# Second layer of a two-layer decoder trunk: norm sums on four column tiles, statistics in PSUM, and another order of gates, layer norm and loads

### What is the reference?

```python
def conv_branch(proj, dw_w, dw_b, ln_g, ln_b):         # layer 1; BRANCH_WIDTH = 1536
    u, g, xq, gate = jnp.split(proj, [...], axis=-1)
    glu = u * jax.nn.sigmoid(g)
    y = lax.conv_general_dilated(glu, dw_w[:, None, :], window_strides=(1,),
        padding=[(30, 0)], feature_group_count=1536, ...) + dw_b
    y = jax.nn.silu(layernorm(y, ln_g, ln_b))          # mean and variance over 1536 channels
    return y, xq, gate

for i in range(2):                                     # x: (16, 2048, 1024) f32
    h = rmsnorm(x, norm_pre_g[i])
    if i == 0: branch, xq, gate = retention_branch(h @ ret_w_in, positions)
    else:      branch, xq, gate = conv_branch(h @ conv_w_in, ...)
    xa = memory_attention(xq, mem_k, mem_v)            # 4 heads over 256 memory rows
    y = jnp.concatenate([branch, xa], axis=-1) * jax.nn.silu(gate)
    x = x + rmsnorm(y @ w_out, norm_post_g[i])
```

### What was edited?

Even blocks are no longer summed alone: after each odd block, four matmuls of 32 columns put y and y squared of two blocks on the four column tiles of bank 5. After block 11 the sums are copied to bf16 with their remainder (`ln_split`), and four full-width matmuls (`ln_join`) spread the two totals over all partitions in banks 5 and 6; the mean's sum stays in bank 5, the reciprocal deviation is written to bank 6, and the norm reads both there. The scores alternate between banks 6 and 7. Gates leave the loop, except one each in blocks 8 to 11; the other twelve follow it, with nine steps of the norm, and the last five norm steps go under the first five tiles of the next section. `glu_load` of block cb+3 moves behind `glu_store` of block cb+4. The y and y squared buffers are four each instead of three.

```diff
 # head_tiles, section behind a section 1
-        e.ln_stats(k)
-        if n == 16: ... ln_std at tile 3, blocks 0 to 8 at tiles (3, 5, 7, 8, 9, 10, 11, 13, 15)
+        for i in range(n):
+            tile(i)
+            if LN_INSIDE + i < 14:                      # LN_INSIDE = 9
+                e.ln_block(k, LN_INSIDE + i)
 # out_proj: the five norm_block() calls between its tiles are gone
 # section1
     for cb in range(12):
...
-        if cb + 3 < 12:
-            e.glu_load(k, cb + 3)
         if cb < 4:
             e.mem_scores(1, k, 2 * cb + 1)
         if cb >= 2:
             e.ln_sum(k, cb - 2)
...
         if cb < 8:
             e.gate_in(k, 4 + cb)
-        else:
-            gate(1)
...
             e.glu_store(k, 4 + cb)
+        if cb + 3 < 12:
+            e.glu_load(k, cb + 3)
-        if cb >= 4:
-            gate(1)
...
     e.conv_cast(k, 11)
-    if after is not None:
-        e.mem_values(1, k)
+    gate(1)
     e.ln_sum(k, 11)
+    gate(1)
+    e.ln_split(k)
+    gate(1)
+    e.ln_join(k)
+    gate(1)
+    e.ln_stats(k)
+    for i in range(8):
+        gate(1)
+        if i == 0:
+            e.ln_std(k)
+        e.ln_block(k, i)
+    e.mem_values(1, k)
+    e.ln_block(k, 8)
 # TensorE
-  t.matmul(bank(5), lhsT=ones[:], rhs=ybb[cb % 3][:], ...)      # every block
-  t.matmul(bank(6), lhsT=ones[:], rhs=ysqb[cb % 3][:], ...)
+  if cb % 2 == 0: return
+  for q, src in enumerate((ybb[(cb - 1) % 4], ysqb[(cb - 1) % 4], ybb[cb % 4], ysqb[cb % 4])):
+      ins = t.matmul(psum[32 * q:32 * q + 32, 5, :], lhsT=ones, rhs=src[:], start=(cb == 1), stop=(cb == 11))
+ def ln_join(self, k):
+      mm(bank(5), [(sum_y, sum_hi[:]), (sum_y, sum_lo[:])]).then_inc(s_full[5], 1)
+      mm(bank(6), [(sum_sq, sum_hi[:]), (sum_sq, sum_lo[:])]).then_inc(s_full[6], 1)
 # mem_scores
-  b = 7 if L == 1 else tile_bank()
+  b = 6 + p if L == 1 else tile_bank()
 # VectorE, ln_block
-  v.tensor_tensor(out=convT[:, j, :], in0=convT[:, j, :], in1=MEAN[:], op=ALU.subtract)
+  v.scalar_tensor_tensor(out=convT[:, j, :], in0=bank(5), scalar=-1.0 / BW, in1=convT[:, j, :], op0=ALU.mult, op1=ALU.add)
-  v.tensor_tensor(out=convT[:, j - 1, :], in0=convT[:, j - 1, :], in1=RSTD[:], op=ALU.mult)
+  v.tensor_tensor(out=convT[:, j - 1, :], in0=bank(6), in1=convT[:, j - 1, :], op=ALU.mult)
 # ScalarE, ln_std
-  a.activation(out=RSTD[:], in_=VAR[:], func=AF.Exp, scale=-0.5)
+  a.activation(out=bank(6), in_=VAR[:], func=AF.Exp, scale=-0.5)
```

More of the change, by code:

```diff
@@ L30 @@
 NWS = 3
-LN_TILES = (3, 5, 7, 8, 9, 10, 11, 13, 15)
+LN_INSIDE = 9
 OUT_ROWS = (12, 13, 14, 15, 0, 1, 2, 3, 4, 5, 6, 7, 8, 9, 10, 11)
@@ L64, in make_consts @@
     c["c_ident"] = np.eye(128, dtype=np.float32)
-    c["c_ones"] = np.ones((128, 128), dtype=np.float32)
+    even = (np.arange(128) // 32 % 2 == 0).astype(np.float32)[:, None]
+    c["c_sums"] = np.concatenate([np.ones((128, 32)), np.tile(even / 32.0, (1, 128)),
+                                  np.tile((1.0 - even) / 32.0, (1, 128))], axis=1).astype(np.float32)
     c["c_half4"] = (0.5 * np.tile(np.eye(32), (4, 1))).astype(np.float32)
@@ L97, in walk @@
     L, k = secs[-1]
-    e.ln_stats(k)
[L99 to L105, removed]
-    e.mem_values(1, k)
-    e.ln_block(k, 12)
-    e.ln_block(k, 13)
+    for j in range(LN_INSIDE, 14):
+        e.ln_block(k, j)
     for nb in range(2):
@@ L165, in head_tiles, with out_proj @@
         k = before[1]
[L166 to L175, removed]
-        else:
[L177 to L188, removed]
+        for i in range(n):
+            tile(i)
+            if LN_INSIDE + i < 14:
+                e.ln_block(k, LN_INSIDE + i)
+def out_proj(e, before, tile):
     if before is None:
@@ L201, in out_proj @@
     e.residual_load(L, k, 2)
[L202 to L209, removed]
     e.out_half(L, k, 0, 0)
-    norm_block()
-    norm_block()
     if L == 1:
         tile(0)
-        norm_block()
         tile(1)
-        norm_block()
     e.out_half(L, k, 0, 1)
@@ L236, in section0 @@
     e.ret_keys(16 * k)
-    out_proj(e, before, k, lambda j: e.feature(0, k, j))
+    out_proj(e, before, lambda j: e.feature(0, k, j))
     gates = iter(range(4, 20))
@@ L314, in first @@
             e.glu_store(k, i // 2 - 1)
-        if i in (5, 7):
-            e.glu_load(k, i // 2 - 2)
+        if i == 7:
+            e.glu_load(k, 0)
     head_tiles(e, before, first, 8)
@@ L323, in second @@
             e.glu_store(k, 3)
+            e.glu_load(k, 1)
+        if j == 1:
             e.glu_load(k, 2)
-    out_proj(e, before, 0, second)
+    out_proj(e, before, second)
     gates = iter(range(4, 20))
@@ L331, in gate @@
         for _ in range(n):
-            j = next(gates)
-            if after is not None or j < 8:
-                e.feature(1, k, j)
+            e.feature(1, k, next(gates))
     for cb in range(12):
@@ L402 @@
     first_cast = rope_angle = rope = mem_key = mem_value = qk = value = feature = up = gate_in = nothing
-    glu_store = glu_load = conv = ln_sum = ln_stats = ln_std = ln_block = nothing
+    glu_store = glu_load = conv = ln_sum = ln_split = ln_join = ln_stats = ln_std = ln_block = nothing
     mem_scores = mem_exp = mem_scale = mem_turn = mem_values = nothing
@@ L529, in emit @@
         CWb = [sb(f"CW{i}", [128, 4, 8, 32], BF16) for i in range(3)]
-        ybb = [sb(f"yb{i}", [128, T], BF16) for i in range(3)]
-        ysqb = [sb(f"ysq{i}", [128, T], BF16) for i in range(3)]
+        ybb = [sb(f"yb{i}", [128, T], BF16) for i in range(4)]
+        ysqb = [sb(f"ysq{i}", [128, T], BF16) for i in range(4)]
+        sum_hi, sum_lo = ybb[0], ysqb[0]
         zb = [sb(f"z{i}", [128, T], F32) for i in range(2)]
         ab = [sb(f"ab{i}", [128, T], BF16) for i in range(2)]
-        MEAN = sb("MEAN", [128, T], F32)
         RSTD = sb("RSTD", [128, T], F32)
@@ L537, in emit @@
         ang, red_s, red_c, rt = [b.rearrange("p (c d) -> p c d", c=NCH) for b in
-                                 (MEAN[:, 0:256], RSTD[:, 0:256], RSTD[:, 256:512], VAR[:, 0:256])]
+                                 (VAR[:, 256:512], RSTD[:, 0:256], RSTD[:, 256:512], VAR[:, 0:256])]
         gpost = sb("gpost", [128, 2, D], F32)
@@ L544, in emit @@
         ident = sb("ident", [128, 128], BF16)
-        ones = sb("ones", [128, 128], BF16)
+        sums = sb("sums", [128, 288], BF16)
+        ones, sum_y, sum_sq = sums[:, 0:32], sums[:, 32:160], sums[:, 160:288]
         mask = sb("mask", [128, NH, 128], F32)
@@ L638, in emit @@
         s_ls = sem("ln_sum_done")
-        s_ln = sem("ln_stat")
+        s_ln = sem("ln_variance")
+        s_hi = sem("ln_sums_high")
         s_std = sem("ln_std")
@@ L942, in ln_sum @@
                     def ln_sum(self, k, cb):
-                        if cb == 0:
+                        if cb % 2 == 0:
+                            return
+                        if cb == 1:
                             fill(("lm", k), 5)
-                            fill(("lq", k), 6)
                         t.wait_ge(s_yb, N.at("yb", (k, cb)))
-                        t.matmul(bank(5), lhsT=ones[:], rhs=ybb[cb % 3][:], start=(cb == 0), stop=(cb == 11)
-                                 ).then_inc(s_full[5] if cb == 11 else s_ls, 1)
-                        if cb < 11:
[L950 to L955, removed]
+                        t.wait_ge(*empty(("cv", k, cb)))
+                        for q, src in enumerate((ybb[(cb - 1) % 4], ysqb[(cb - 1) % 4], ybb[cb % 4], ysqb[cb % 4])):
+                            ins = t.matmul(psum[32 * q:32 * q + 32, 5, :], lhsT=ones, rhs=src[:],
+                                           start=(cb == 1), stop=(cb == 11))
+                        ins.then_inc(s_full[5] if cb == 11 else s_ls, 1)
+                        if cb < 11:
+                            N.up("ls", (k, cb))
+                    def ln_join(self, k):
+                        t.wait_ge(*empty(("lm", k)))
+                        fill(("mu", k), 5)
+                        mm(bank(5), [(sum_y, sum_hi[:]), (sum_y, sum_lo[:])]).then_inc(s_full[5], 1)
+                        fill(("sq", k), 6)
+                        mm(bank(6), [(sum_sq, sum_hi[:]), (sum_sq, sum_lo[:])]).then_inc(s_full[6], 1)
                     def mem_scores(self, L, k, i):
@@ L1159, in conv_cast, with ln_split @@
                         v.wait_ge(s_conv, N.at("conv", (k, cb)))
-                        if cb >= 3:
-                            v.wait_ge(s_ls, N.at("ls", (k, cb - 3, 0)))
+                        if cb >= 4:
+                            v.wait_ge(s_ls, N.at("ls", (k, cb - 4 | 1)))
                         elif k:
-                            v.wait_ge(*full(("lm", k - 1)))
-                        v.tensor_copy(out=ybb[cb % 3][:], in_=convT[:, cb, :]).then_inc(s_yb, 1)
+                            v.wait_ge(*full(("sq", k - 1)))
+                        v.tensor_copy(out=ybb[cb % 4][:], in_=convT[:, cb, :]).then_inc(s_yb, 1)
                         N.up("yb", (k, cb))
+                    def ln_split(self, k):
```

(55 more changed lines are left out.)

### Where does the old version spend its time?

How to read it: one execution, slowest core, us unless ns; L and a number is a source line. 1 busy time by engine, 2 the same in 40 slices (tenths; PEclk the granted TensorE clock), 3 DMA queues, 4 the chain that set the end, 5 groups by cost and what they waited for, 6 DMA issues and landing times.

```text
span 2770.1 us, 49266 instructions; the slowest of 8 cores (2738.9 to 2770.1 us)
## 1 busy us (share of the span) xinstructions
PE 2328.0 (84%) x14864; PEld 1125.7 (41%) x14864; DVE 1217.2 (44%) x2962; ACT 1293.8 (47%) x2663; POOL 482.0 (17%) x845
## 2 busy tenths in 40 slices
PE   3678775679998988989888998989988999988885
PEld 1244342334443445434444445434453445433332
DVE  4254351316543267235563257335563256333424
ACT  2365371334554437254463446345463446444442
POOL 2243241001320024001230014001230013100000
PEclk9899897989999999999999999999999999999998
DMA  7985899984447544665437644665537644675753
GB/s 213 281 278 195 250 180 202 203 213 144 163 151 233 177 160 165 194 198 174 156 134 248 199 149 150 214 201 166 181 119 249 197 141 160 197 210 178 224 167 108
DMA packets 205085, 520.86 MB, mean 188 GB/s; under 512 B 23840, under 2 KB 122272, under 8 KB 178976
## 3 DMA queue, kind: packets, MB, share of 16 engines
q1 hardware_dynamic: 186144, 504.24, 57.5%
q0 software_dynamic: 16960, 12.65, 4.1%
q10 hardware_dynamic: 1728, 0.83, 0.1%
HBM read 458.79 MB, written 84.08 MB: 196 GB/s over the span
## 4 chain that ended last, share of the span: by engine, by line
PE 45%; DMA 18%; issue 9%; DVE 9%; ACT 8%; SPq 5%; POOL 4%; ACTq 1%; DVEq 0%; POOLq 0%
PE psum L835 25%; PE psum L1047 12%; DMA glu_s<-stage 9%; PE psum L938 3%; SPq L1804 3%; DMA WS<-wfm_s 2%; DMA convT<-ret_w_in 2%; DVE G L1144 1%; DVE convT L1175 1%; ACT ON L1459 1%; ACT P L1473 1%; POOL small L1601 1%; POOL QK L1556 1%; PE psum L841 1%; DMA convT<-ret_w_out 1%
## 5 line engine op out<-in xcount | busy, mean ns | idle before, releaser
L835 PE MATMUL psum<-hT,WS 128*128 128x512 bf16 x4128 | 986.7, 389 | 98.1 <-DMA WS<-wfm_s 35.8
L835 PEld LDWEIGHTS psum<-hT,WS 128*128 128x128 bf16 x4128 | 393.5, 99 | 601.6 <-issue 196.8
L1047 PE MATMUL psum<-WS,yT 128*128 128x512 bf16 x2048 | 463.2, 388 | 30.8 <-DVE yT L1189 17.7
L835 PE MATMUL psum<-WS,hT 128*128 128x384 bf16 (+1 forms) x2080 | 433.5, 360 | 40.6 <-ACT V L1368 22.4
L1047 PEld LDWEIGHTS psum<-WS,yT 128*128 128x128 bf16 x2048 | 202.9, 100 | 285.5 <-issue 57.8
L1533 POOL TENSOR_TENSOR small<-small,mhalf 128x1 f32<-128x1 f32 x132 | 77.4, 586 | 1374.9 <-DVE small L1284 739.9
L835 PEld LDWEIGHTS psum<-WS,hT 128*128 128x128 bf16 x2080 | 199.3, 99 | 229.5 <-issue 70.0
L1276 DVE TENSOR_TENSOR convT<-psum,gpost 128x512 f32<-128x512 f32 x128 | 88.5, 692 | 428.3 <-ACT junk L1307 427.8
L1391 ACT ACTIVATE yT<-psum 128x512 bf16<-128x512 f32 x256 | 152.7, 597 | 245.6 <-PE psum L835 245.4
L1556 POOL TENSOR_TENSOR QK<-G 128x512 bf16<-128x512 f32 x128 | 171.0, 1342 | 478.7 <-DVE G L1144 478.0
L1307 ACT ACTIVATE junk<-psum 128x512 bf16<-128x512 f32 x128 | 76.4, 597 | 304.3 <-PE psum L1047 303.7
(11 more groups left out here) (99 smaller groups left out, 2728.5 us busy)
## 6 DMA issues: line engine op xcount, KB each, us to landing
WS<-wo_s SPq DMA_DIRECT2D x60, 1024.0 KB, 5.6
WS<-wfm_s SPq DMA_DIRECT2D x53, 1024.0 KB, 7.5
G<-glu_s SPq DMA_DIRECT2D x384, 135.0 KB, 4.0
WS<-wug_s SPq DMA_DIRECT2D x46, 1024.0 KB, 6.5
X<-x SPq DMA_DIRECT2D x64, 512.0 KB, 6.9
X<-xm_s SPq DMA_DIRECT2D x64, 512.0 KB, 6.6
WS<-wqk_s SPq DMA_DIRECT2D x28, 1024.0 KB, 5.1
CW<-cw_s SPq DMA_DIRECT2D x96, 256.0 KB, 4.9
```

The lines of the kernel that those rows point to most:

```text
L835: ins = t.matmul(out, lhsT=l, rhs=r, start=(i == 0), stop=(i == len(pairs) - 1))
L1047: ins = t.matmul(bank(b), lhsT=yT[:, OUT_ROWS[8 * h + i], h_cols(c)], rhs=w_tile(w)[:, i, :], start=(h == 0 and i == 0), stop=(h == 1 and ...
```

### How fast was the old version?

| what | before |
|---|---|
| time, median of 3 runs | 2766.6 us (2759.73 to 2769.34) |
| span of the profiled execution, slowest core | 2770.1 us (cores 2738.9 to 2770.1) |
| PE busy | 2328.0 us, 84% |
| ACT / DVE / POOL busy | 47% / 44% / 17% |
| mean granted clock, all cores | 0.952 to 0.960 |
| DMA | 520.86 MB, mean 188 GB/s |
| DVE on 128x512 f32 (L1175, L1182) | 682 and 684 ns median |
| ACT Silu of the norm, L1444 | 813 ns mean, x96 |
| one table load on ACT (L1391 at 1217.92 us) | 1.28 us |
| G loads, CW loads, glu stores, median to landing | 4.0, 4.9, 6.5 us |

### What did the forecast say?

Section 1 was taken as bound by TensorE, so only its work and waits count. Gross gain 134 us less 56 us of losses gave 78 us net, so about 2690 us, range 2630 to 2755.

### Did it help?

Faster: a run takes 3.3% less time than it did.

The changed kernel takes 2679.8 us (median of 4 runs, 2674.19 to 2683.13) against 2768.0 for the kernel before; the ratio is 0.9668, 95% interval 0.9636 to 0.9699, so 3.3% or some 92 us faster. The span of the profiled execution fell from 2770.1 to 2672.7 us and TensorE's busy time from 2328.0 to 2291.1 us. The mean granted clock of the cores was 0.952 to 0.960 in the profiled execution before and 0.964 to 0.970 in the one after; in the other three runs of the changed kernel it was 0.952 to 0.971.

What follows compares the result with a forecast made beforehand.

Steps and rivals of the forecast that it cites:

- gate weights: TensorE's wait for the weights of the gates, 35.8 us: asked for earlier relative to their use, 20 us gained.
- The scores: Memory scores waiting 66.2 us for exponentials of earlier scores in the same bank: two banks remove about 55 us.
- The gated output: Output projection's 17.7 us wait for yT: norm mostly done before it, so about 14 us go.
- The sums: Norm sums: 24 per group become 6 column-tiled sets and 4 full matmuls, 5.5 us become 2.4, saving 25 us.
- The clock: Matmuls slowed behind long waits, 6.46 us instead of 3.62: two fewer slow stretches per group give some 20 us.
- The price: Losses set against the gains: late copies in the shorter loop and work behind it, together 56 us.
- copies that come late: Loop without most gates: DMA share about 0.92 in blocks 4 to 7, short blocks 8 to 11, 3 us per group.
- the tail: Behind the loop: ScalarE table loads between gates, VectorE with norm and memory values at once, 4 us per group.
- its table loads: Behind the loop, ScalarE must load tables for Ln, Exp and Silu between gates, 1.28 us each.

### Why was the prediction right, and where its steps missed?

The forecast was 2690 us (2630 to 2755), faster; measured were 2679.8 against 2768.0. The net was right, while its largest single cause was not named, and several misses cancelled.

**Main cause.** The change is faster first because the loads of the convolution's copies stand behind the store of the next block in the one queue that issues them. Ahead of it, each load held the queue until its own store had landed, and the next store and the weights stood behind. That move alone, on the kernel before, took 2723.4 us (ratio 0.982, 50 of the 92 us); its trace waits 1.2 us for the gate weights instead of 35.8 and is busy for 12 us less. Undone alone in the changed kernel it took 2793.2 us, ratio 1.0075: without it the rest of the change is a small loss. The queue's waits for stores to land went from 347.4 us to 162.0 in the changed kernel.

**The other 42 us** are the second bank for the scores. With one bank again, the changed kernel took 2724.3 us (ratio 0.9844), which is not told from the later loads alone on the kernel before (0.9820): the difference is 7 us, with some 14 to either side. So the sums on column tiles, the norm in PSUM and the move of gates and norm show no gain of their own; what the sums do is leave bank 6 free in the loop, where the scores take it. The traces of these two runs show why: the changed kernel waits 70.3 us for taps and copies where the other waits 29.9, which eats most of what the waits for yT, V and stage give back.

**Step that failed: the loads.** The prediction has no term for the place of the loads. It put 20 us of gain for gate weights "asked for earlier relative to their use". The wait for these weights did fall, by 34 us (35.8 to 2.1), but the move of the loads alone removes nearly all of it with the gates where they were. The page before showed it: 9% of the chain of waits was the store glu_s<-stage, where no TensorE line ever waits for a store. That share had to be asked for its place in time; it stands between two loads of the same queue. The Trainium skill, in DMA: Bandwidth & Descriptors, section "Two DMAs through the same engine are not ordered", asks that the issuing engine wait on the first DMA's semaphore ahead of the DMA that reads its data. The kernel does that, before and after, and no run here leaves the wait out; what the traces add is the price of the place where it stands.

**The scores.** Forecast 55 us for two banks. The trace lost 52 us of that wait (66.2 to 14.3), and with one bank again the kernel was 49 us slower. This step was right. On the kernel before with the later loads, with the second scores in a bank that tiles share, only 18 us came, as 42 us of new waits arose.

**The gated output.** Forecast 14 of 17.7 us; all 17.7 went. Not forecast: the waits for V and stage fell by another 14 and 17 us. The two runs that left gates and norm in place kept them (22 and 24 us for V, 18 and 16 for stage), so they belong to that part of the change; that it is ScalarE and VectorE without the norm among the first tiles is likely and was not tried by itself.

**The sums.** Forecast 25 us, from 0.24 us for four column-tiled matmuls. That was read from sets of the convolution, which follow one another; a lone set among full-width matmuls costs 0.43 us. So 24 x 0.22 = 5.2 us a group become 6 x 0.43 + 4 x 0.22 = 3.5, and 8 groups save 14 us. With full-width matmuls in place of the tiled ones the kernel took 2687.1 us (ratio 0.9687 against 0.9668), which is not told from no difference. The Trainium skill says in TensorEngine Tiling (Array Packing), section "Key Properties", that changing the tiling mode drains TensorE. By that rule the trace agrees: 0.10 us more ahead of the set, 0.33 instead of 0.24 in it.

**The clock.** Forecast 20 us; TensorE's busy time fell by 37 us, of which some 14 are the sums, so about 23. The size was right, in part by luck. The forecast's own rows do not give 20: two stretches per group that are 6.46 - 3.62 = 2.84 us shorter make 45. And 23 is a net: the full-width tiles and the output projection lost 36 us of busy time (986.7, 433.5 and 463.2 became 964.7, 428.0 and 454.3), the convolutions gained 14 (192.4 to 206.2) behind their longer waits.

**The price.** Forecast 24 us for copies that come late and 32 for the tail. The wait for copies and taps grew by 61 us (28.7 to 89.5). In blocks 4 to 7 the DMA share is 1.05, where 0.92 was forecast from unchanged bytes (0.69 x 32.6 over 32.6 - 7.2 would be 0.89); 7.3 MB moved there instead of 6.4. With 256 of 796 KB less to load per block the kernel took 2632.0 us, 46 less. The tail was cheaper: the waits for gate outputs, the split of the sums and the transposed rows rose by 6, 4 and 10 us. One reason is that its table loads are not three. In a tail of the changed kernel Ln and Exp take one and the gates behind them another:

```profile
1230.60 1.28 ACT L1427 ACT_TABLE_LOAD   x1
...
1233.33 1.28 ACT L1384 ACT_TABLE_LOAD   x1
```

Both traces have 49 table loads in all, so none was added. Together the price was 81 us instead of 56; the unforeseen gains on V, stage and the weights made up for it.

**Sum by the traces**: gone are 52 (scores), 34 (weights), 18 (yT), 14 (V), 17 (stage) and 37 (busy time), together 172 us; come are 61 and 20. That leaves 91. The two profiled executions differ by 97 us, of which small waits are the rest, and the ratio gives 92.

What stays open: what the gates and norm behind the loop would be worth without the longer wait for copies, and how the 24 us between the later loads with shared score banks (ratio 0.9754) and the changed kernel divide between them, the column tiles and the free bank.

### What carries over to other kernels?

In a queue that issues in order, put a transfer that must wait for an earlier one's landing behind all that is ready, the next store above all: the cost otherwise is store, landing and load in a row for each block, and it shows as a store in the chain of waits. Filler work in a loop hides such a chain, so look for it before the filler is moved, and work out the DMA share of the shorter loop (here 0.69 became 1.05). A second buffer pays when nothing else takes turns in it: a free bank gave 49 us in the changed kernel, a shared one 18 in the kernel before with the later loads. Several edits made at once can hide that some bring nothing: here two of them, the later loads and the second bank, carry the whole gain.

### What did the runs show of the hardware that was not expected?

Four 32-column matmuls on four column tiles that stand alone between full-width ones hold TensorE for 0.43 us and not the 0.24 us per four of a long series of them; against four full-width ones (0.86 us) that halves the time, and does not quarter it.

Waits can cost more than their length. Behind a wait of 2.61 us, and behind one of 2.60 with 0.61 us of work and 0.56 us of waiting after it, the 32 matmuls of a convolution took 3.31 and 3.25 us instead of 1.91. The mean granted clock was 0.56 of full speed over 1195.70 to 1199.10 us and 0.57 over 1209.30 to 1212.70, so most of each stretch ran at the lower of the two levels, 1.2 of 2.4 GHz. Behind 1.52 us of waiting at 1180.50 the same 32 took 1.91. PE's timeline of the kernel after:

```profile
1180.50 1.91 PE L913 MATMUL psum<-G,CW 128*32 128x512 bf16 x32 [1.52 <-DMA CW<-cw_s]
...
1195.77 3.31 PE L913 MATMUL psum<-G,CW 128*32 128x512 bf16 x32 [2.61 <-DMA CW<-cw_s]
...
1201.52 1.91 PE L913 MATMUL psum<-G,CW 128*32 128x512 bf16 x32
...
1208.19 0.61 PE L816 MATMUL psum<-ident,hb 128*128 128x128 bf16 x8 [2.60 <-DVE hT L1066]
1209.36 3.25 PE L913 MATMUL psum<-G,CW 128*32 128x512 bf16 x32 [0.56 <-DMA CW<-cw_s]
```
